# Low parts of the second weight halves of units 87 to 92 made by GpSimd instead of VectorE, in a two-block kernel on Trainium2

## What was changed

The set of units whose second low half is GpSimd's grows by units 87 to 92. For these six, VectorE skips the second subtraction, GpSimd does it in its own program, and TensorE's and the loads' waits go by GpSimd's semaphore instead of VectorE's.

```diff
-POOL_HALF = frozenset([0, *range(26, 33), *range(78, 87)])
+POOL_HALF = frozenset([0, *range(26, 33), *range(78, 93)])
```

## The program it belongs to

```python
def second_block(x, ...):
    u = rmsnorm(x, norm_mix_g)
    proj = u @ w_in                      # 1024 x 9240
    (gq, gk, gv, gz, ga, gb, fq, fk, fv, ff, gate_a, gate_b) = split(proj)
    qkv = silu(causal_depthwise_conv(concat([gq, gk, gv]), gdn_conv_w))
    # 8 heads of 128; q and k are l2-normalised
    o_a = gated_delta_rule_chunked(qh, kh, vh, g, beta)   # chunks of 64, a triangular solve in each
    y_a = (rmsnorm(o_a, gdn_norm_g) * silu(gz)) @ w_proj_gdn
    o_b = forgetting_attention(fqh, fkh, fvh, log_f)      # 8 heads, causal softmax with a bias
    y_b = o_b @ w_proj_fox
    merged = sigmoid(gate_a) * y_a + sigmoid(gate_b) * y_b
    h = x + merged @ w_out
    return h + square(relu(rmsnorm(h, norm_mlp_g) @ w_up)) @ w_down
```

## The kernel as it stood

| what | value |
| --- | --- |
| median of 3 runs | 925.94 us (921.86 to 926.43) |
| profiled execution: its time, its span | 922.02 us, 920.3 us |
| TensorE busy | 897.4 us (98%) |
| VectorE busy | 576.9 us (63%) |
| ScalarE busy | 496.5 us (54%) |
| GpSimd busy | 135.4 us (15%) |
| VectorE low parts (L825) | 275 operations, 325.9 us |
| GpSimd low parts (L667) | 17 operations, 43.6 us |

### Its profile

One profiled execution on the slowest core, in us unless ns is written; L12 is line 12 of the kernel. 1 busy time (PEld: TensorE's weight loads), 2 busy tenths in 40 slices (PEclk: granted clock), 3 DMA queues, 4 the chain that ended last, 5 costly groups with the idle time before them and its releaser, 6 DMA issues.

```text
span 920.3 us, 15630 instructions
## 1 busy us (share of the span) xinstructions
PE 897.4 (98%) x6459; PEld 832.8 (90%) x6459; DVE 576.9 (63%) x832; ACT 496.5 (54%) x743; POOL 135.4 (15%) x151
## 2 busy tenths in 40 slices
PE   8999999999999999989999989999999999999998
PEld 7898999889999988768898988999999899998886
DVE  4556554778878845565667887855466665555442
ACT  5576864556666534556566663422554565553340
POOL 6011101511111100222334210000100001210000
PEclk9999999999999999999999999999999999999999
DMA  8743365665555657246444445542345556666560
GB/s 283 257 154 110 98 229 159 209 210 195 195 185 172 205 178 266 92 155 212 137 124 142 147 140 143 151 134 70 118 137 188 188 166 195 195 204 195 183 205 23
DMA packets 132441, 155.26 MB, mean 169 GB/s; under 512 B 9337, under 2 KB 106004, under 8 KB 132244
## 3 DMA queue, kind: packets, MB, share of 16 engines
q1 hardware_dynamic: 125844, 151.78, 50.9%
q10 hardware_dynamic: 6528, 2.50, 1.1%
HBM read 152.03 MB, written 2.24 MB: 168 GB/s over the span
## 4 chain that ended last, share of the span: by engine, by line
PE 82%; DVE 9%; ACT 4%; DMA 2%; issue 2%; POOL 1%; SPq 0%; POOLq 0%; ACTq 0%
PE ps L1948 71%; PE ps L1911 3%; PE ps L1979 3%; PE ps L2206 2%; DVE wl L825 2%; PE ps L1908 2%; DVE gkq L859 1%; DVE gv L859 1%; ACT wh L1413 1%; DMA raw<-in_w_in 1%; DVE mt L1259 1%; ACT gkq L1617 1%; DVE gv__83 L1090 0%; DMA U<-blocks 0%; ACT sS L1603 0%
## 5 line engine op out<-in xcount | busy, mean ns | idle before, releaser
L825 DVE TENSOR_TENSOR wl<-raw,wh 128x1024 fp32r<-128x1024 f32 (+1 forms) x275 | 325.9, 1202 | 182.0 <-ACT wh L1413 181.8
L1948 PE MATMUL ps<-xh,wh 128*128 128x256 f32 x1280 | 362.9, 284 | 1.0 <-ACT xh L1461 1.0
L1948 PE MATMUL ps<-xh,wl 128*128 128x256 f32 x1280 | 355.2, 278 | 0.3 <-POOL wl L667 0.3
L1948 PE MATMUL ps<-xl,wh 128*128 128x256 f32 x1280 | 352.0, 278 | 0.0
L1413 ACT ACTIVATE wh<-raw 128x1024 fp32r<-128x1024 f32 (+1 forms) x292 | 287.0, 1025 | 110.7 <-PE ps L1948 97.9
L1948 PEld LDWEIGHTS ps<-xh,wh 128*128 128x128 f32 x1280 | 241.8, 189 | 3.9 <-issue 1.4
L1948 PEld LDWEIGHTS ps<-xh,wl 128*128 128x128 f32 x1280 | 240.6, 188 | 0.5 <-POOL wl L667 0.5
L1948 PEld LDWEIGHTS ps<-xl,wh 128*128 128x128 f32 x1280 | 239.7, 188 | 0.4
L667 POOL TENSOR_TENSOR wl<-raw,wh 128x1024 fp32r<-128x1024 f32 (+1 forms) x17 | 43.6, 2565 | 78.3 <-ACT wh L1413 77.7
L1948 PE MATMUL ps<-wh,f2L 128*128 128x512 f32 x128 | 49.8, 389 | 0.0
L1948 PE MATMUL ps<-wh,f2H 128*128 128x512 f32 x128 | 49.8, 389 | 0.0
(11 more groups left out here) (327 smaller groups left out, 1387.7 us busy)
## 6 DMA issues: line engine op xcount, KB each, us to landing
raw<-in_w_in SPq DMA_DIRECT2D x55, 1024.0 KB, 5.0
raw<-in_w_up SPq DMA_DIRECT2D x38, 1024.0 KB, 5.2
raw<-in_w_down SPq DMA_DIRECT2D x26, 1024.0 KB, 5.0
raw<-in_w_out SPq DMA_DIRECT2D x8, 1024.0 KB, 5.0
raw<-in_w_proj_fox SPq DMA_DIRECT2D x4, 1024.0 KB, 5.1
raw<-in_w_proj_gdn SPq DMA_DIRECT2D x4, 1024.0 KB, 5.0
raw<-in_w_conv_branch SPq DMA_DIRECT2D x4, 512.0 KB, 3.5
raw<-in_w_att_branch SPq DMA_DIRECT2D x4, 512.0 KB, 3.4
```

Of the source, the lines that this page charges most:

```text
L825: e.tensor_tensor(L, R, H.bitcast(F32), ALU.subtract).then_inc(lo.sem)
L1948: k = e.matmul(o, l, r, start=opens, stop=done and n == ends[c], skip_group_check=True)
```

## A guess before measuring

The prediction took VectorE, not TensorE, to set the pace around the delta rule's heads; 925.94 us less 2.2 us of TensorE's stops, with nothing for the other four moves, gave 923.7 us, range 920.0 to 927.5 us.

## Measured

The edit cost 0.71% of the run time.

The kernel became slower: 929.05 us median (925.86 to 934.21) beside 921.95 us (919.9 to 928.09) for the kernel before, a ratio of 1.0071 with a 95% interval of 1.0052 to 1.009, some 6.5 us.

A forecast was written before the change was run, and what follows sets the result against it.

The forecast's parts named there:

- VectorE sets the pace around the heads: Around the delta rule's heads VectorE, not TensorE, sets the pace: busy 19.2 of 20 us from 540 to 560 us.
- TensorE's two stops: Between 540 and 560 us TensorE stops 1.4 us for ScalarE's squares and 1.2 us for VectorE's masked products.
- Of these stops 2.2 us go: Moves at 537.20 and 545.40 us each shift VectorE's chain about 1.1 us, removing some 2.2 of 2.6 us.
- The other four moves: Moved subtractions not right ahead of TensorE's stops, where ScalarE, TensorE or a transfer ends last; given no gain.
- The way to end slower: GpSimd's low parts take 2.98 instead of 1.22 us, holding raw buffers and later loads 1.8 us longer; slower: 0.07.
- No contention between VectorE and GpSimd: VectorE's operations beside the GpSimd one at 511.34 us show no stretching, so no contention was charged.
- The slower case: All six low parts exposed on TensorE with nothing gained: 925.94 + 10.6 = 936.5 us; chance of slower 0.07.
- The sum: Whole-kernel forecast: 925.94 - 2.2 = 923.7 us.

## Review

### Why the prediction was wrong

The main cause of the slower time is when the 1 MB load of unit 95 went out. With unit 92's second low part on VectorE, program order put it behind the eighth head's products, and the load that waits for it was issued 2.6 us after the first of the two 512 KB stores that these products start. On GpSimd it was done ahead of them, and the load went out 1.05 us before that store. The second store then took 7.8 instead of 4.3 us. The inverses of the delta rule (`Yt`) are made from what these stores write, so they came late, and TensorE waited for them 6.2 instead of 1.4 us and then ran for a while at the lower of its two clock levels. With all six moves kept and only this load held back until the stores and the read-back behind them had landed, the kernel took 0.9998 of the time before (0.9973 to 1.0022) instead of 1.0071.

- *VectorE sets the pace around the heads, and TensorE's two stops, 1.4 us for ScalarE's squares and 1.2 us for VectorE's masked products, hang on it.* The mechanism worked: the first stop went, 1.3 us of waits were left for the products, and by unit 88 the kernel had made up 1.08 us.
- *Of these stops 2.2 us go.* Mis-sized. Of the 2.6 us of stops 1.3 us went, and by unit 89 0.63 us of the 1.08 were left. With only units 87 to 91 moved the ratio was 0.9998 (0.9976 to 1.0021), so no gain that can be measured.
- *The other four moves fall where something else ends last, and get nothing.* This step failed: a term put at nothing cost some 9.7 us by itself (1.05% of 921.89 us). "Something else ends last" was read as "no effect", though the low part of unit 92 also releases a transfer. With unit 92 alone moved the ratio was 1.0105 (1.0076 to 1.0134); with all but it, 0.9998. In the kernel before, with nothing moved to GpSimd and only VectorE's low part of unit 92 made earlier, the load got ahead of the store in the same way, and the ratio was 1.0107 (1.0082 to 1.0132).
- *The way to end slower: loads come later, since GpSimd's subtraction takes longer.* For the load that mattered this had the wrong sign. GpSimd's subtraction does take 2.4 to 3.1 us, but that load came earlier against the stores beside it, from 2.6 us behind the first of them to 1.05 us ahead. TensorE's wait for GpSimd's low parts, 0.3 us in all before, was 0.6 us after.
- *No contention between VectorE and GpSimd.* Wrong, though not the main cause. One GpSimd operation beside which VectorE showed no stretching was taken as proof. It was the one in which VectorE's subtraction had started first, so that GpSimd waited (2.98 us, where it takes 2.40 us when it starts first). The other way round VectorE waits: its subtraction at 568.61 us lasted 2.93 us, until 571.54 us, which is, within 0.05 us, GpSimd's end (568.06 + 2.40 = 570.46 us) and the 1.13 us that pass from the start of such a subtraction to the next operation where nothing is held up. The Trainium skill, page "SBUF — State Buffer", section "SBUF: two separate sides", has the rule: the port pair that both engines use is taken whole by whichever starts first, and a VectorE operation competes for it with a GpSimd one that reads SBUF if it has two inputs from SBUF. The trace agrees: the subtractions with two SBUF inputs waited (2.93, 1.74 and 1.38 us instead of 1.22), while the head products, with one input in PSUM, kept their 0.74 us beside GpSimd. The hold-up makes the eighth head's last products about 1.7 us later. With the load held back and this hold-up kept the time was that of before within the interval, so it wasn't what made the kernel slower.
- *The slower case adds up delays alone, six of 1.8 us.* The clock was left out of it. Behind the wait of 6.2 us the granted clock was 0.50 from 600 to 605 us, 1.2 instead of 2.4 GHz, and the first four transposes took 1.09 instead of 0.63 us; from the inverses to the end the trace lost 1.95 us more, of which the share of the clock isn't measured. Behind the wait of 1.4 us in the kernel before it stayed at 1.00.
- *The sum starts from 925.94 us.* That was the median of three runs; over 19 runs the kernel before took 921.95 us. So the time came out 5.35 us above the forecast of 923.7 us, but the change itself was missed by more: 2.2 us less were forecast, and some 6.5 us more were measured.

What stays open: moving unit 92 alone (1.0105) looks dearer than all six (1.0071), but the intervals overlap, so whether the other five give something back in that case isn't settled. How the 16 DMA engines share time between the load and the stores wasn't measured by itself; the runs show only that the order in which they are issued decides.

### What to carry to other kernels

An operation that is off the path can still release a transfer: before moving it, list what waits for its semaphore, and see which transfers of a latency-bound chain stand beside the one that it sets off. Here a load of 1 MB issued one microsecond ahead of two stores that the chain hangs on made each land some 3.6 us later, one issued beside the read-back delayed that by some 3 us, and it was enough to hold that one load back by a wait on the chain's own semaphore. Look at the transfer's place in both traces before judging the engine that made it move.

### What the runs showed of the hardware that was not expected

- A store's landing depends on who is first. Two stores of 512 KB took 3.0 and 4.3 us with a 1 MB load issued 2.2 us behind the second, and 6.7 and 7.8 us with that load issued 1.05 us ahead of the first. A 128 KB read-back issued together with the load took 7.1 us, and with the load held behind it 3.6 us.
- With the load held behind the read-back TensorE waited 2.5 us for `Yt`, ran on, and from 595 to 600 us showed a mean granted clock of 0.70. In the kernel before it waited 1.4 us there, and the clock stayed at 1.00.
- TensorE's rate differs between executions at a granted clock of 1.00. From 250 to 300 us, far ahead of the first changed instruction, the profiled execution of before ran 443 matmuls and that of after 427 (windows, the row of before and then that of after); all five other kernels' profiled executions had 443 or 444. The same load of weights went out at 189.43 and 189.50 us in the two, a later one at 291.70 and 295.26 us, one at 349.44 and 354.08 us; so this stage makes the 4.67 us with which the table above begins. What sets the rate isn't shown. It is why two single traces must be compared by stretches and not by their ends.

```profile
250.00:300.00 50.00, 50.00 (x443) 50.00 (x442) 40.78 (x60) 30.94 (x47) 7.66 (x5) 1.00 0.57 191
```

```profile
250.00:300.00 50.00, 50.00 (x427) 50.00 (x426) 39.49 (x58) 29.78 (x45) 6.30 (x5) 1.00 0.55 179
```
